# bf16 copies of the weights in a DRAM scratch, and projection work placed between the tasks of a decoder-layer kernel

## The chip, the cores and the metric

One Trainium2 chip, all 8 cores. Each core runs the same program on 2 of the 16 batch entries, with the whole set of weights in its own memory, and exchanges nothing with the others. The metric is the device time of the slowest core in microseconds.

## What is computed

One decoder layer on x of (16, 2048, 1024) in float32. Two mixers read one projection `W_in` (1024 x 2840); their outputs are joined, projected by `W_out` and added to x; a squared-ReLU feed-forward of width 4096 follows.

```python
proj = rms_norm(h, ln1) @ w_in              # q, kc, vc, ks, vs, kw, vw, gates, rq, rk, rv, rg
o_nsa = nsa_mixer(...)                      # 8 query heads, 2 kv groups, head dim 64
o_ret = retention_mixer(rq, rk, rv, rg)     # 4 heads, chunks of 128, gated by silu(rg)
h = h + concat([o_nsa, o_ret]) @ w_out
h = h + square(relu(rms_norm(h, ln2) @ w_up)) @ w_down
```

The sparse mixer adds three branches, each times a sigmoid gate: attention over compressed blocks (an MLP with `cmp_wk1` and `cmp_wv1` makes one key and value from 32 positions), attention over the 8 best blocks of 64 (chosen by the scores of the first branch), and a sliding window of 256.

## The kernel before

A core works through 8 chunks of 512 positions, 4 for each of its batch entries (`for b`, `for ci`). A chunk has these stages, in the order of the program:

1. **Projection.** 12 tasks (`tasks`), each 8 matmuls of 128x512 with `W_in` stationary, then for eight of them a norm: ScalarE squares the result (`sqb`), TensorE sums with `onesb`, ScalarE takes Ln and Exp (`rstd_t`), VectorE multiplies (`qnb`), TensorE rotates with `rt`, VectorE adds the rotary terms. The work is staggered in a loop over `k`: task k's matmuls, task k-1's norm, then what `fillers[k]` holds, then task k-2's rotation. VectorE can write only 64 of the 128 rows to their place in `QT`, `ksT`, `kwT`, `rqxT` or `rkT`; the other 64 go to `uptmp` and are moved down by a small SP DMA. `QT` is one tile to the dependence tracker, so VectorE's next write into it waits for the last such DMA. Tasks 0 to 3 use the weight item S0, 4 and 5 use S1, 6 and 7 S2, 8 to 11 S3. The function `after_kc` (after task 5) projects vc with S1, `kw_tile` (k = 8 to 11) projects vs, vw and the gates, `rv_tile` (k = 12, 13) rv with S4; all of them use one accumulator bank (`psC`), which ScalarE empties. Behind the loop 4 x 8 matmuls with S5 make rg, and ScalarE takes Silu of it into `rgs`.
2. **Compression** (items CK and CV), then **attention**: for each group g of 2, the compressed branch of 4 heads, the choice of blocks on VectorE (`mneg`), the window branch of 4 heads, the selected branch of 4 heads. Scores and the product with the values are pipelined two steps deep (`pipe_push`), and pieces of the retention mixer are put between (`next_piece`). Between window and selected branch the pipeline is flushed, 4 transposes turn `mneg`, and 4 ScalarE copies write it as rows 64 to 95 of the queries in `QT`, so that the score matmul adds the mask.
3. **Output projection** (O0, O1), norm, and **feed-forward**: 8 rounds of an up (U) and a down (D) item. The next chunk's x is loaded, normed and transposed inside it.

**Weights** don't stay on the core. They are float32 in DRAM and are brought in as 26 items of 1 MB (bf16) for each chunk, in a fixed list (`add_item`), into 4 slots `WS`, by `wget(idx)`, which issues up to item idx + 2. All go through the queue of POOL, whose DMAs can convert float32 to bf16. Item S1 is eight DMAs of 64 columns each into one slot; since the tracker sees one tile, each waits until the one ahead has landed. SP's queue carries x, the output and the small moves.

**Queues.** `dma()` waits on the issuing engine for the writer and the readers of its tiles, and for the DMA that used the same semaphore 12 DMAs earlier. At the start `setup_bias` loads `cmp_wk1` and `cmp_wv1` into WS and makes 64 tiny matmuls, the first that TensorE has; everything else on TensorE stands behind them.

Of the kernel before, what the change touches and what calls it, by code (L numbers as in the profile page):

```python
# [271 lines left out]
def build(NB=2, NCH=NCH_FULL, consts=None, tab_dt=F32, dbg=(), stage=99):  # L272
# [24 lines left out]
    with ExitStack() as es:  # L297
# [156 lines left out]
        for b in range(NB):  # L454
            for ci in range(NCH):
                key = (b, ci)
                d = {}
                d["S0"] = add_item([(lambda s: s.re("p (kc n) -> p kc n", kc=8), wsrc_cols(w_in_d, 0, 512))])
                parts = []
                for j, c0 in enumerate([512, 512, 576, 576, 640, 640, 704, 704]):  # L460
                    parts.append((lambda s, j=j: s.re("p (kc n) -> p kc n", kc=8)[:, :, j * 64:(j + 1) * 64],
                                  wsrc_cols(w_in_d, c0, c0 + 64)))
# [4 lines left out]
                d["S5"] = add_item([(lambda s: s.re("p (kc n) -> p kc n", kc=8), wsrc_cols(w_in_d, 2328, 2840))])
                d["CK"] = add_item([(lambda s: s.re("p (i m) -> p i m", i=16),
                                     V(wk1_d.ap.rearrange("(i p) m -> p i m", p=128), ()))])
# [722 lines left out]
```

How the kernel before makes its waits and increments, by code:

```python
    def _ticket(self, X, idx):  # L99
        k = bisect.bisect_left(X.tick_idx, idx)
        if k < len(X.tick_idx):
            return X.tick_val[k]
        assert X.last is not None and X.n - 1 >= idx
        X.count += 1
        X.last.then_inc(X.sem, 1)
        X.tick_idx.append(X.n - 1)
        X.tick_val.append(X.count)
        return X.count
# [1 line left out]
    def _wait(self, E, ref):  # L110
        if ref[0] == "dma":
            _, si, val = ref
            key = ("d", si)
            if E.seen.get(key, 0) >= val:
                return
            E.h.wait_ge(self.dsems[si][0], val)
            E.seen[key] = val
        else:
            _, xn, idx = ref
            X = self.E[xn]
            tk = self._ticket(X, idx)
            if E.seen.get(xn, 0) >= tk:
                return
            E.h.wait_ge(X.sem, tk)
            E.seen[xn] = tk
        self.nwaits += 1
# [50 lines left out]
    def dma(self, qn, out, in_, **kw):  # L177
# [1 line left out]
        if E.n > 0 and (not E.tick_idx or E.tick_idx[-1] < E.n - 1):  # L179
            self._ticket(E, E.n - 1)
        self._deps(E, [out], [in_])
        pl = self.dpool[qn]
        si = pl[self.dnext[qn] % len(pl)]
        self.dnext[qn] += 1
        sem, val = self.dsems[si]
        if val > 0:
            self._wait(E, ("dma", si, val))
        inst = E.h.dma_start(out=out.ap, in_=in_.ap, **kw)
        inst.then_inc(sem, 16)
        self.dsems[si][1] = val + 16
        E.last = inst
        E.n += 1
```

## Time and profile before

| | |
|---|---|
| median of 2 runs | 3838.25 us (3827.91 to 3848.59) |
| the profiled execution | 3745.28 us, span of its slowest core 3743.5 us |
| TensorE matmul busy | 2577.1 us (69%) |
| ScalarE, VectorE busy | 1518.1 us (41%), 1301.5 us (35%) |
| granted TensorE clock, mean of core 0 | 0.728 |
| weight queue (POOL), share of 16 DMA engines | 41.7%, 223.40 MB written |
| SP's queue | 4.4%, 54.42 MB |

The profiled execution is 93 us (2.4%) shorter than the median of the timed runs. Busy times are those of the slowest core; a share of the span is an average over stages that are limited by different things. The granted clock is given as a share of 2.4 GHz, or for one stretch as the mean of what it had there. DMA rates in the profile count the bytes written.

### The profile page before, as it was taken

To read this page: it belongs to the slowest core of one execution; us is meant where nothing else is said; L and a number is where in the kernel's file an instruction comes from. 1 tells how busy PE (TensorE), PEld (TensorE's weight loads), DVE (VectorE), ACT (ScalarE), POOL (GpSimd) and SP (SyncE) were. 2 spreads that over 40 slices of the span, in tenths; PEclk is the share of its full clock that TensorE was granted. 3 is DMA by queue.
4 is the path that set the end of the run, shared out by engine and by line. 5 is a ranking of instruction groups with operands and counts; after the bars stand their busy time and mean duration, and the time that the engine had idled before them with its cause. 6 is when DMAs were issued, how large, how long until landed. Compare 5 with 4: busy or idle time off the path is not lost.

```text
span 3743.5 us, 45351 instructions; the slowest of 8 cores (3702.6 to 3743.5 us)
## 1 busy us (share of the span) xinstructions
PE 2577.1 (69%) x14175; PEld 1224.7 (33%) x14336; DVE 1301.5 (35%) x3129; ACT 1518.1 (41%) x3177; POOL 241.8 (6%) x286
## 2 busy tenths in 40 slices
PE   1758956678556785566867587656867568675778
PEld 0323323333323332333323233323323233232333
DVE  2433343234422244222335334423334223342223
ACT  1353324542255433554324532354324553245542
POOL 2000010000100011000010001100010000100000
PEclk9757785589855898556987598756977559875579
DMA  7804774047810378200776067800776007770036
GB/s 114 117 6 62 114 121 66 6 72 136 130 24 6 62 127 135 39 6 15 127 131 90 6 106 135 121 6 13 128 123 99 6 1 118 126 117 1 1 56 125
DMA packets 285834, 280.71 MB, mean 75 GB/s; under 512 B 75232, under 2 KB 240224, under 8 KB 285344
## 3 DMA queue, kind: packets, MB, share of 16 engines
q0 software_dynamic: 265568, 223.40, 41.7%
q1 hardware_dynamic: 20032, 54.42, 4.4%
q8 instruction: 119, 1.95, 0.2%
q14 instruction: 115, 0.94, 0.1%
HBM read 477.05 MB, written 16.78 MB: 132 GB/s over the span
## 4 chain that ended last, share of the span: by engine, by line
PE 46%; ACT 18%; DMA 14%; issue 11%; DVE 9%; ACTq 1%; DVEq 0%; POOL 0%; POOLq 0%; SPq 0%
PE pb L500 45%; DMA sb_WS<-w_in 8%; ACT sb_PT L514 7%; DMA sb_WS<-w_up 5%; ACT sb_t L514 2%; ACT sb_tokb L514 2%; ACT L514 2%; DVE sb_T L517 2%; DVE sb_xh L517 2%; PE pb L503 2%; ACT sb_big4k L514 1%; ACT sb_QT L514 1%; DVE sb_o_nsa L517 1%; DVE sb_innb L517 1%; DVE sb_otmp L517 1%
## 5 line engine op out<-in xcount | busy, mean ns | idle before, releaser
L500 PE MATMUL pb<-sb_T,sb_WS 128*128 128x512 bf16 x2872 | 714.3, 403 | 221.9 <-DMA sb_WS<-w_in 172.1
L514 ACT ACTIVATE sb_PT<-pb 128x512 bf16<-128x512 f32 (+3 forms) x1056 | 493.6, 488 | 522.3 <-PE pb L500 508.1
L500 PE MATMUL pb<-sb_WS,sb_actT 128*128 128x512 bf16 x2015 | 505.6, 397 | 84.3 <-DVE sb_xh L517 74.0
L517 DVE TENSOR_TENSOR sb_xh<-sb_xh,pb 128x512 f32<-128x512 f32 x576 | 392.8, 687 | 455.1 <-PE pb L500 440.3
L500 PEld LDWEIGHTS pb<-sb_T,sb_WS 128*128 128x128 bf16 x2944 | 298.9, 102 | 605.3 <-issue 328.2
L500 PE MATMUL pb<-sb_QT,sb_ksT 96*128 96x512 bf16 x640 | 383.3, 616 | 66.0 <-ACT sb_QT L514 56.3
L500 PE MATMUL pb<-sb_vs_aug,sb_PT 128*128 128x65 bf16 x2176 | 238.8, 244 | 242.4 <-ACT sb_PT L514 228.1
L514 ACT ACTIVATE sb_relu_t<-pb 128x512 f32<-128x512 f32 x256 | 152.8, 597 | 615.2 <-PE pb L500 614.2
L500 PEld LDWEIGHTS pb<-sb_vs_aug,sb_PT 128*128 128x128 bf16 x2176 | 183.6, 131 | 463.1 <-issue 462.2
L500 PEld LDWEIGHTS pb<-sb_WS,sb_actT 128*128 128x128 bf16 x2048 | 193.8, 101 | 378.8 <-issue 213.4
L500 PE MATMUL pb<-sb_WS,sb_T 128*128 128x512 bf16 (+1 forms) x1519 | 277.2, 336 | 38.0 <-ACT sb_rv L514 20.8
L524 DVE TENSOR_SCALAR sb_rd<-pb 128x4 f32<-128x4 f32 x192 | 30.9, 161 | 605.7 <-PE pb L500 605.5
L500 PE MATMUL pb<-sb_vw_aug,sb_PT 128*128 128x65 bf16 x720 | 101.6, 243 | 158.7 <-ACT sb_PT L514 151.1
L514 ACT ACTIVATE sb_sqb<-pb 128x512 bf16<-128x512 f32 x64 | 37.9, 592 | 387.2 <-PE pb L500 387.2
L500 PEld LDWEIGHTS pb<-sb_WS,sb_T 128*128 128x128 bf16 x1536 | 131.7, 100 | 176.0 <-issue 73.5
L188 POOL DMA_DIRECT2D sb_WS<-w_up x64 | 58.9, 920 | 1861.7 <-PE pb L500 1861.7
L514 ACT ACT_TABLE_LOAD x105 | 134.7, 1283 | 99.7 <-DVE sb_ss L544 56.9
L514 ACT ACTIVATE sb_actT<-sb_relu_t 128x512 bf16<-128x512 f32 x256 | 161.2, 630 | 23.7 <-ACT sb_relu_t L514 0.4
L517 DVE TENSOR_TENSOR sb_T<-pb,sb_lnw 128x512 bf16<-128x512 bf16 x128 | 88.0, 690 | 202.1 <-PE pb L503 194.3
L500 PE MATMUL pb<-sb_trile,sb_ident 128*128 128x128 bf16 x512 | 154.1, 301 | 0.0
L500 PE MATMUL pb<-sb_QT,sb_kwT 64*128 64x384 bf16 (+1 forms) x352 | 139.2, 395 | 20.8 <-ACT sb_big4k L514 13.1
L503 PE MATMUL pb<-sb_ident,sb_tokb 128*128 128x128 bf16 x768 | 72.5, 259 | 110.0 <-DVE sb_T L517 46.6
(152 smaller groups left out, 2609.5 us busy)
## 6 DMA issues: line engine op xcount, KB each, us to landing
sb_WS<-w_up POOLq DMA_DIRECT2D x64, 1024.0 KB, 13.7
sb_WS<-w_down POOLq DMA_DIRECT2D x64, 1024.0 KB, 10.3
sb_WS<-w_in POOLq DMA_DIRECT2D x40, 1024.0 KB, 14.0
sb_xh<-x SPq DMA_DIRECT2D x8, 2048.0 KB, 8.8
sb_WS<-w_out POOLq DMA_DIRECT2D x16, 1024.0 KB, 13.4
out<-sb_xh SPq DMA_DIRECT2D x8, 2048.0 KB, 7.4
sb_big4k<-x SPq DMA_DIRECT2D x28, 512.0 KB, 4.9
sb_WS<-cmp_wk POOLq DMA_DIRECT2D x9, 1024.0 KB, 12.4
```

The source lines that it names most:

```text
L188: inst = E.h.dma_start(out=out.ap, in_=in_.ap, **kw)
L500: lambda h: h.matmul(out.ap, lhsT.ap, rhs.ap, start=start, stop=stop, skip_group_check=True))
L503: return op("pe", [out], [in_, idn], lambda h: h.transpose(out.ap, in_.ap, idn.ap))
L514: return op("act", outs, ins, lambda h: h.activation(out.ap, in_.ap, func, scale=sc, **kw))
L517: return op(eng, [out], [a, b], lambda h: h.tensor_tensor(out.ap, a.ap, b.ap, alu))
L524: return op("dve", [out], ins, lambda h: h.tensor_scalar(out.ap, a.ap, a1, a2, op0))
```

## The change

Right after the constants, POOL issues 60 DMAs from DRAM to DRAM that write bf16 copies of `w_in`, `cmp_wk1`, `cmp_wv1`, `w_out`, `w_up` and `w_down` into scratch tensors. Eight of the 60 fill `s1_t`, the columns of item S1 side by side, 64 columns each. All loads of items now read the copies, and are issued from SP instead of POOL; S1 is one DMA. S5 comes second in the list. The vc projection moves from behind task 5 to k = 6 and 7, the four rg tiles from behind the loop to k = 1 to 4. The mask's transposes and copies move from behind the window branch to the start of its fourth head, and the flush between window and selected branch goes. `setup_bias` still reads float32 through POOL.

```diff
+        def scratch(name, src_v, rows, cols, piece_rows):
+            t = nc.dram_tensor("scr_" + name, [rows, cols], BF16, kind="Internal").ap()
+            trs = []
+            for r0 in range(0, rows, piece_rows):
+                tr = Tr(f"scr_{name}_{r0}")
+                dma("pool", V(t[r0:r0 + piece_rows, :], (tr,)), V(src_v.ap[r0:r0 + piece_rows, :], ()))
+                trs.append(tr)
+            return V(t, trs)
+
+        w_in_b = scratch("w_in", w_in_d, D, 2840, 128)
+        s1_t = nc.dram_tensor("scr_s1", [D, 512], BF16, kind="Internal").ap()
+        s1_trs = []
+        for j, c0_ in enumerate([512, 512, 576, 576, 640, 640, 704, 704]):
+            tr = Tr(f"scr_s1_{j}")
+            dma("pool", V(s1_t[:, j * 64:(j + 1) * 64], (tr,)), V(w_in_d.ap[:, c0_:c0_ + 64], ()))
+            s1_trs.append(tr)
+        s1_b = V(s1_t, s1_trs)
+        wk1_b = scratch("wk1", wk1_d, 2048, 256, 512)
+        wv1_b = scratch("wv1", wv1_d, 2048, 256, 512)
+        w_out_b = scratch("w_out", w_out_d, D, D, 256)
+        w_up_b = scratch("w_up", w_up_d, D, 4096, 64)
+        w_down_b = scratch("w_down", w_down_d, 4096, D, 256)
...
-                d["S0"] = add_item([(lambda s: s.re("p (kc n) -> p kc n", kc=8), wsrc_cols(w_in_d, 0, 512))])
...
+                d["S0"] = add_item([(lambda s: s.re("p (kc n) -> p kc n", kc=8), wsrc_cols(w_in_b, 0, 512))])
+                d["S5"] = add_item([(lambda s: s.re("p (kc n) -> p kc n", kc=8), wsrc_cols(w_in_b, 2328, 2840))])
+                d["S1"] = add_item([(lambda s: s.re("p (kc n) -> p kc n", kc=8), wsrc_cols(s1_b, 0, 512))])
...
-                    dma("pool", viewfn(slot), src)
+                    dma("sp", viewfn(slot), src)
...
-                    tasks[-1]["after"] = after_kc
...
+                    def rg_tile(t_):
+                        s5_ = wget(wi["S5"]).re("p (kc n) -> p kc n", kc=8)
+                        pb = psC()
+                        for kc in range(8):
+                            mm(pb, xT[:, kc, t_ * 128:(t_ + 1) * 128], s5_[:, kc, :], start=(kc == 0), stop=(kc == 7))
+                        act(rgs[:, t_, :], pb, AF.Silu)
+
+                    for t_ in range(4):
+                        fillers[1 + t_] = [lambda t_=t_: rg_tile(t_)]
+                    fillers[6] = [lambda: vc_g(0)]
+                    fillers[7] = [lambda: vc_g(1)]
...
+                            if r == 3:
+                                emit_mask()
...
-                        pipe_flush()
-                        pb = psA()
-                        pbb = pb.bitcast(BF16)
```

In the first projection stage TensorE's rows read as follows before; `sb_T_0` with `sb_WS` last is a task's 8 matmuls, `sb_sqb` the sum of squares, `sb_qnb` the rotation. This is the piece from the first two tasks to the fourth:

```order
L500 MATMUL pb<-sb_T_0,sb_WS 128x512 x16
L500 MATMUL pb<-sb_sqb,sb_onesb 128x512
L500 MATMUL pb<-sb_T_0,sb_WS 128x512 x8
L500 MATMUL pb<-sb_sqb,sb_onesb 128x512
L500 MATMUL pb<-sb_qnb,sb_rt 128x512
L500 MATMUL pb<-sb_T_0,sb_WS 128x512 x8
L500 MATMUL pb<-sb_sqb,sb_onesb 128x512
```

And in the change, the same piece of TensorE's order, where `sb_WS,sb_T_0` is a tile of rg:

```order
L520 MATMUL pb<-sb_T_0,sb_WS 128x512 x16
L520 MATMUL pb<-sb_sqb,sb_onesb 128x512
L520 MATMUL pb<-sb_WS,sb_T_0 128x512 x8
L520 MATMUL pb<-sb_T_0,sb_WS 128x512 x8
L520 MATMUL pb<-sb_sqb,sb_onesb 128x512
L520 MATMUL pb<-sb_WS,sb_T_0 128x512 x8
L520 MATMUL pb<-sb_qnb,sb_rt 128x512
L520 MATMUL pb<-sb_T_0,sb_WS 128x512 x8
```

Each of k = 1 to 4 has gained 8 matmuls; on ScalarE a Silu (`sb_rgs`) now stands behind each Ln and Exp pair of these k.

SP's order at the boundary from one chunk to the next in the change, from the last feed-forward items:

```order
L188 DMA sb_WS<-scr_w_up 128x8x512
L188 DMA sb_WS<-scr_w_down 128x4x1024
L188 DMA sb_WS<-scr_w_in 128x8x512 x2
L188 DMA out<-sb_xh 128x4x1024
L188 DMA sb_xh<-x 128x4x1024
L188 DMA sb_WS<-scr_s 128x8x512
L188 DMA sb_WS<-scr_w_in 128x8x512
L188 DMA sb_QT<-sb_uptmp 64x512 x2
L188 DMA sb_WS<-scr_w_in 128x8x512
```

Before, the rows with `sb_WS` stood on POOL, and SP had only the store, the load of x and the small moves here. S1 (`scr_s`) now stands behind the store and the load of `xh`, and the first small moves into `QT` stand behind S1 and S2.

POOL's order at the start in the change, from the last constants to the last DMA it has at all:

```order
L188 DMA sb_wv<-cmp_wv 128x2x64
L188 DMA scr_w_in<-w_in 32x11360 x8
L188 DMA scr_s<-w_in 1024x64 x8
L188 DMA scr_wk<-cmp_wk 16x8192 x4
L188 DMA scr_wv<-cmp_wv 16x8192 x4
L188 DMA scr_w_out<-w_out 16x16384 x4
L188 DMA scr_w_up<-w_up 16x16384 x16
L188 DMA scr_w_down<-w_down 16x16384 x16
L188 DMA sb_ksT<-c_E 32x2048 x2
L188 DMA sb_WS<-cmp_wk 128x16x256
L188 DMA sb_WS<-cmp_wv 128x16x256
```

Before, `sb_ksT<-c_E` followed `sb_wv<-cmp_wv` at once. The two loads that TensorE's first matmuls need now stand behind all 60 conversions.

## Rows read from the trace of the kernel before

**Rows 1.** Span and granted clock by core.

```profile
core 0: 3743.5 us, clock 0.728
```

**Rows 2.** Waits: engine and line, what it waited for, us in total, times, longest.

```profile
PE pb L500 <- DMA sb_WS<-w_in: 172.1, 8, 24.8
...
PE pb L500 <- ACT sb_QT L514: 56.3, 16, 4.8
...
PE pb L500 <- DMA sb_WS<-cmp_wk: 46.8, 1, 46.8
...
PE pb L500 <- DMA sb_WS<-w_up: 15.3, 12, 2.6
```

**Rows 3.** Timeline, TensorE, two projection stages: start, us, what, [idle before, releaser].

```profile
92.74 3.49 PE L500 MATMUL pb<-sb_T,sb_WS 128*128 128x512 bf16 x8 [2.52 <-DMA sb_WS<-w_in]
...
481.17 3.62 PE L500 MATMUL pb<-sb_T,sb_WS 128*128 128x512 bf16 x15
...
495.42 0.38 PE L500 MATMUL pb<-sb_qnb,sb_rt 128*128 128x512 bf16 x1
520.56 3.57 PE L500 MATMUL pb<-sb_T,sb_WS 128*128 128x512 bf16 x8 [24.76 <-DMA sb_WS<-w_in]
...
566.24 7.07 PE L500 MATMUL pb<-sb_WS,sb_T 128*128 128x512 bf16 x32
```

**Rows 4.** Timeline, POOL and SP queues, the same stage.

```profile
474.01 0.87 POOL L188 DMA_DIRECT2D sb_WS<-w_in  x1 [14.58 <-PE pb L500]
...
513.87 3.50 POOL L188 DMA_DIRECT2D sb_WS<-w_in  x4 [2.93 <-DMA sb_WS<-w_in]
...
490.54 0.38 SPq L188 DMA_DIRECT2D sb_xh<-x  x1
```

**Rows 5.** Timeline, ScalarE, the same stage.

```profile
484.88 0.60 ACT L514 ACTIVATE sb_sqb<-pb 128x512 bf16<-128x512 f32 x1 [1.13 <-PE pb L500]
486.08 1.28 ACT L514 ACT_TABLE_LOAD   x1 [0.60 <-PE pb L500]
487.37 0.69 ACT L514 ACTIVATE sb_rstd_t<-pb,sb_epsb 128x512 f32<-128x512 f32 x1
488.15 0.63 ACT L514 ACTIVATE sb_rstd_t<-sb_rstd_t 128x512 f32<-128x512 f32 x1
```

**Rows 6.** Timeline, VectorE, the first chunk's projection stage.

```profile
105.25 0.68 DVE L517 TENSOR_TENSOR sb_QT<-sb_big4k,sb_t 64x512 bf16<-64x512 f32 x1 [4.33 <-DMA sb_QT<-sb_uptmp]
```

**Rows 7.** Timeline, the start, POOL and TensorE.

```profile
30.59 0.51 POOL L188 DMA_DIRECT2D sb_ksT<-c_E  x1 [20.22 <-DMA sb_ksT<-c_E]
...
46.84 0.99 PE L500 MATMUL pb<-sb_pek,sb_WS 128*128 128x1 bf16 x32 [46.84 <-DMA sb_WS<-cmp_wk]
```

**Rows 8.** Windows: span, busy and count by engine, granted clock, DMA share, GB/s written.

```profile
450.00:455.00 5.00, 5.00 (x21) 1.80 (x19) 3.42 (x6) 0.00 (x0) 0.00 (x0) 0.81 1.17 193
...
482.00:490.00 8.00, 5.05 (x22) 1.99 (x21) 2.50 (x10) 4.92 (x8) 0.87 (x1) 1.00 0.94 276
...
510.00:520.00 10.00, 0.00 (x0) 0.00 (x0) 0.00 (x0) 0.00 (x0) 4.38 (x5) 0.50 0.58 36
...
352.00:481.00 129.00, 118.11 (x450) 47.45 (x458) 48.59 (x79) 35.11 (x60) 11.56 (x14) 0.80 0.74 113
481.00:566.00 85.00, 45.42 (x256) 20.87 (x260) 39.10 (x65) 25.33 (x49) 11.03 (x12) 0.82 0.79 127
```

**Rows 9.** DMA issues: tile and source, queue, count, KB each, median us to landing.

```profile
sb_xh<-x SPq DMA_DIRECT2D x8, 2048.0 KB, 8.8
```

**Rows 10.** Timeline, TensorE, then ScalarE, from window to selected branch.

```profile
637.13 0.63 PE L503 MATMUL pb<-sb_ident,sb_mneg 128*96 128x128 bf16 x4 [0.37 <-DVE sb_rd L524]
642.17 1.44 PE L500 MATMUL pb<-sb_QT,sb_ksT 96*128 96x512 bf16 x3 [4.40 <-ACT sb_QT L514]
644.57 0.38 PE L500 MATMUL pb<-sb_vs_aug,sb_PT 128*128 128x65 bf16 x4 [0.96 <-ACT sb_PT L514]
...
639.40 2.62 ACT L514 ACTIVATE sb_QT<-pb 32x512 bf16<-32x512 bf16 x4
```

More of the change, by code:

```diff
@@ L468, in build @@
+                d["S1"] = add_item([(lambda s: s.re("p (kc n) -> p kc n", kc=8), wsrc_cols(s1_b, 0, 512))])
+                d["S2"] = add_item([(lambda s: s.re("p (kc n) -> p kc n", kc=8), wsrc_cols(w_in_b, 768, 1280))])
+                d["S3"] = add_item([(lambda s: s.re("p (kc n) -> p kc n", kc=8), wsrc_cols(w_in_b, 1304, 1816))])
+                d["S4"] = add_item([(lambda s: s.re("p (kc n) -> p kc n", kc=8), wsrc_cols(w_in_b, 1816, 2328))])
                 d["CK"] = add_item([(lambda s: s.re("p (i m) -> p i m", i=16),
[L469 removed]
+                                     V(wk1_b.ap.rearrange("(i p) m -> p i m", p=128), wk1_b.trs))])
@@ L635, in chunk_body, with vc_g @@
                         return
-                    def after_kc():
+                    def vc_g(g):
                         s1_ = wget(wi["S1"]).re("p (kc n) -> p kc n", kc=8)
-                        for g in range(2):
+                        if True:
                             pb = psC()
@@ L763, in chunk_body @@
                         return
-                    if stage < 1.6:
-                        return
-                    s5 = wget(wi["S5"]).re("p (kc n) -> p kc n", kc=8)
-                    for t_ in range(4):
-                        pb = psA()
-                        for kc in range(8):
-                            mm(pb, xT[:, kc, t_ * 128:(t_ + 1) * 128], s5[:, kc, :], start=(kc == 0), stop=(kc == 7))
-                        act(rgs[:, t_, :], pb, AF.Silu)
                     if stage < 3:
@@ L962, in chunk_body, with emit_mask @@
                         ts(mneg[:, :, 64:96], sctmp, -NEG, NEG, ALU.mult, ALU.add)
+                        def emit_mask(g=g):
+                            pb = psA()
+                            pbb = pb.bitcast(BF16)
+                            for qs in range(4):
+                                transpose(pbb[0:96, qs * 128:(qs + 1) * 128], mneg[:, qs, :], ident)
+                            for r_ in range(4):
+                                act(QT[64:96, g * 4 + r_, :], pbb[64:96, 0:512], AF.Copy)
                         for r in range(4):
@@ L1009, in chunk_body @@
                                 pipe_flush()
-                        pipe_flush()
-                        pb = psA()
-                        pbb = pb.bitcast(BF16)
-                        for qs in range(4):
-                            transpose(pbb[0:96, qs * 128:(qs + 1) * 128], mneg[:, qs, :], ident)
-                        for r in range(4):
-                            act(QT[64:96, g * 4 + r, :], pbb[64:96, 0:512], AF.Copy)
                         for r in range(4):
```

23 lines of the change are left out of this document (7 added, 16 removed).

## Prediction, made before the changed kernel was run

> **What bounds the kernel now.** I read the spans by core first [rows 1]: the slowest core takes 3743.5 us. Then the list of waits, since the change takes away waits of TensorE: it waits 172.1 us for `w_in`, 56.3 us for the mask in `QT`, 15.3 us for `w_up`, and 46.8 us at the start for `cmp_wk1` [rows 2]. The timeline of one chunk boundary tells what the first is made of. Task 4 starts at 520.56 after 24.76 us of waiting for S1 [rows 3]. POOL issued S1's first strip at 474.01 and its last after 513.87, each behind the landing of the one ahead [rows 4], while the DMA engines were 0.58 busy and wrote only 36 GB/s [rows 8]. So the wait is one of chained latencies. The first chunk's is 2.5 us [rows 3], which leaves about 24 us for each of the other seven. The feed-forward, 129 us in that chunk, is different: TensorE is 118 us busy in it at a granted clock of 0.80, between 1.2 and 2.4 GHz in the mean [rows 8]. Faster weights give nothing there. In the attention stage hardly a weight moves.
>
> **The start: a new cost.** TensorE's first matmuls wait for `cmp_wk1` until 46.84 [rows 7]. In the changed order that load stands behind `ksT`, and `ksT` behind 60 conversions. The queue serves in order: before, POOL stood 20.22 us until the first, small `ksT` load had landed behind the tables ahead of it, since the second waits for the first [rows 7]. So what the conversions last is put ahead of 46.84, and since ScalarE and VectorE start behind `setup_bias`, nothing covers it. The loss is the whole conversion.
>
> How long is that? The elements are 2.91 M (w_in), 0.52 M (S1), 1.05 M (wk1, wv1), 1.05 M (w_out), 8.39 M (w_up, w_down): 13.9 M, that is 55.7 MB read and 27.8 MB written. No row shows DRAM to DRAM. Converting loads wrote 193 GB/s in the best stretch; a float32 store of the output wrote 276 GB/s [rows 8].
> - Lower bound: the write to DRAM is free, 27.8 MB / 193 GB/s = 144 us.
> - Upper bound: conversion and a DRAM write add up, 144 + 27.8/276 = 144 + 101 = 245 us.
> - The S1 strips come on top, since their rows are short: at 36 GB/s, 10 us carried 2.75 strips of 131 KB in 5.8 us of the engines' time [rows 8], 2.1 us each, 8 x 2.1 = 17 us; twice that, 34 us, if a 128 B write costs double.
>
> The middle for the large part is 195. I go above it, since a DRAM copy reads and writes in one memory: 83.5 MB at the 2 x 193 = 386 GB/s that the best stretch read gives 216. With 17 for the strips: **233 us**. Ends: 161 and 279.
>
> The Trainium skill (HBM Reference, Specifications) gives about 358 GB/s of HBM for a core when its pair is also active; by that the conversion's 83.5 MB would take an estimated 233 us, and the start 250 with the strips. The trace's best stretch lies 8% above that figure, so I keep the trace's. The skill (DMA: Bandwidth & Descriptors, Specifications) also says that a transfer under 512 B does a read-modify-write, which speaks against the strips; no row here shows a short write to DRAM.
>
> **The projection stage.** Before, from 481.17 to the end of rg at 566.24 + 7.07 = 573.3 [rows 3], 92 us. What moves:
>
> *S1's wait.* S1 is one DMA, but on SP behind the store and the load of `xh`. The load is issued at 490.54, after the store has landed [rows 4], and takes 8.8 us to land [rows 9], so until 499.3 the queue is busy. 1 MB at the 276 GB/s of a plain copy [rows 8] is 3.8 us more: S1 is there at about 503.5, 17 us earlier than task 4's start at 520.56.
>
> *rg in k = 1 to 4.* Each gains 8 matmuls (1.8 us, from 7.07 for 32) on TensorE, which idles there, and on ScalarE a Silu. Silu and Ln are not in one table: before, a table was loaded ahead of the first Ln (486.08, 1.28 us) [rows 5]. Now ScalarE does in each k: square 0.60, table 1.28, Ln 0.69, Exp 0.63, table 1.28, Silu 0.60, that is 5.1 us against TensorE's 1.9 + 1.8 + 0.4 = 4.1. So k = 2, 3 and 4 start 5.1 us apart, the first after k = 1's Silu: k = 2 has its matmuls at 487.5 and its square behind Silu at 490.7; task 4 could start at about 499. It waits for S1 until 503.5. The table loads are thus nearly covered by S1's wait; without that cover they cost 3 us against before, where TensorE stood ready for task 4 at 495.8 [rows 3].
>
> *After task 4.* Before, 45.7 us pass from 520.56 to 566.24. Task 4 ran at 1.2 GHz after the wait (3.57 us for 8 matmuls against 1.89), 1.7 us of it. `vc` behind task 5 waits for its own bank twice and moves into gaps, 3 us. Against it stand the last Silu with its table, 2 us, and the small moves into `QT`: VectorE's write waits for them (4.33 us in the first chunk [rows 6]) and they now share a queue with S1, S2 and S3. I take 2 us. So 45 us, then compression starts at 503.5 + 45 = 548, less 2 for gaps that only S1 filled: 546.
>
> Saving per boundary 573.3 - 546 = **27 us**, seven times: 189. Ends: 20 (two of the three writes into `QT` wait 4 us longer, behind 1 MB on SP) and 34 (S1 hidden fully, 4.5 us more, and the table loads overlapped). In the first chunk the wait was 2.5 us and the rg tail is the same 7 us: 8 us.
>
> **The mask.** 16 times TensorE waits 3.5 us on average for the four copies [rows 2], 2.62 us of ScalarE work [rows 10]. The move doesn't hide them: the next score matmul, of the fourth head's window, reads `QT` too, which is one tile to the tracker, and TensorE stands as long as before. What goes is the drain and the refill around it: 0.37 ahead of the transposes and 0.96 behind the first scores [rows 10]. 16 x 1.3 = **21 us**; ends 0 and 56, the whole wait.
>
> **Other loads.** `w_up`'s 15.3 us of waits [rows 2] end with half the bytes to read: 12 us. SP's weight loads wait for slots at the places where POOL's did, and `big4k` loads stand between them; a slot comes free two items ahead, so no wait follows.
>
> **Sum.** Lost: 233. Saved: 189 + 8 + 21 + 12 = 230. Net +3 us on the profiled 3743.5. The median of the runs shown, 3838, lies 93 us above the profiled execution; I put the same net on it: 3841, rounded to **3840 us**.
>
> **Rivals.**
> *A. The start costs more than the chunks give.* One mechanism: a DRAM to DRAM copy that converts runs well below a load, because reads and writes meet in one memory and few long rows are in flight. For it: the plain store wrote 276 GB/s where converting loads read 386 [rows 8], so a write is dearer than a read. Against it: converting loads keep 16 engines busy at 386 GB/s read. It decides (slower by over 2%, 77 us) from a conversion of 307 us, that is under 96 GB/s written for the large part; at 80 GB/s it would be 348 + 17, and the time 3838 + 365 - 230 = 3973. Chance 0.14.
> *B. The start is cheap.* The conversion runs at the 193 GB/s of the best stretch, 161 us with the strips, a boundary gives 31 us and the mask 30: 161 - 217 - 8 - 30 - 12 = -106, 3732. For it: a copy that reads and writes may be bound by the engines alone. Against it: 8 cores do this at once from the first microsecond. Chance 0.13.
> *C. The projection stage gives half,* because SP's one queue puts its small moves behind weights and VectorE becomes the bound: 7 x 14 = 98, net +94 at the same start, 3932. Against it: VectorE is 39 us busy in 85 us of the stage [rows 8], so it takes long waits. Chance 0.06.
> *D. The forecast,* start and boundaries cancel: 0.67.
>
> About 2% is what a measurement of this kernel can tell from no change, 3761 to 3915. From the cases: faster 0.13 (B), within 2% 0.67 (D), slower 0.20 (A and C). The range takes the ends: start 161 to 279, boundaries 140 to 238, and cuts the corner where all ends meet: 3765 to 3935. The forecast's own range is 3790 to 3890.
>
> **What would show it.** In the profile after: TensorE's first matmul at about 280 us (46.8 + 233), and the DMA engines fully busy until then; table loads on ScalarE up by about 64, eight in each chunk; the w_in wait down from 172.1 to 7 x 4; each boundary's projection stage (store of the output to the first compression matmul) near 65 us instead of 92; the wait for `QT` still near 56; the feed-forward unchanged at its clock near 0.80. A first matmul before 200 or after 330 breaks the term for the start; a stage over 75 us breaks the boundary term; a wait for `QT` under 20 us in all breaks the reading of the tracker.

## The result, and the profile of the changed kernel

| | before | changed |
|---|---|---|
| median of all timed runs | 3747.53 us (3734.25 to 3848.59, 10 runs) | 3943.19 us (3827.73 to 4016.37, 11 runs) |
| the profiled execution | 3745.28 us | 3835.73 us |
| span of the slowest core | 3743.5 us | 3834.7 us |
| ratio to before | | **1.0231, 95% interval 1.0184 to 1.0278** |

The changed kernel is slower by 2.3%. The interval lies on both sides of 2%: that it is slower is clear, whether by more than 2% is not. In a part of the executions of either kernel one die is granted a lower clock, which the ratio leaves out and the two medians don't; without them the changed kernel takes 3828 to 3836 us and the one before 3734 to 3754. So my 3840 us lies beside the first of these ranges by luck: I had put my sum on a median of 3838 that was itself high. What I worked out was a difference of +3 us. The difference between the two profiled spans is +91.

By stages, each stage summed over the 8 chunks (start of the first projection, then first projection matmul, first compression matmul, first down-projection matmul, and so on, read from the timelines of TensorE):

| us | before | changed | difference | forecast |
|---|---|---|---|---|
| up to the first projection matmul | 76.1 | 333.7 | +257.6 | +233 |
| projection, chunk 1 | 74.4 | 69.6 | -4.8 | -8 |
| projection, chunks 2 to 8 | 636.8 | 485.4 | -151.4 | -189 |
| compression and attention | 1990.7 | 1991.7 | +1.0 | -21 |
| feed-forward | 957.4 | 946.5 | -10.9 | -12 |

The table is of the slowest core. Over all eight cores the projection stage of chunks 2 to 8 fell from 90.1 us in the mean (88.1 to 91.8) to 69.2 (68.8 to 69.5).

The start, POOL then TensorE in the changed kernel (start us, us, what, [idle before, releaser]), answers to [rows 7]:

```profile
290.79 0.50 POOL L188 DMA_DIRECT2D sb_ksT<-c_E  x1 [44.31 <-DMA sb_ksT<-c_E]
291.31 1.19 POOL L188 DMA_DIRECT2D sb_WS<-cmp_wk  x1
...
303.71 0.99 PE L520 MATMUL pb<-sb_pek,sb_WS 128*128 128x1 bf16 x32 [303.71 <-DMA sb_WS<-cmp_wk]
```

The small load of `ksT` now lands behind the copies, at 290.8 instead of 30.6, and TensorE begins 256.9 us later. The windows of that stretch (columns as in [rows 8]) tell the copies' rate; the second holds the eight strips of S1, which landed from 85.15 to 105.87:

```profile
30.00:50.00 20.00, 0.00 (x0) 0.00 (x0) 0.00 (x0) 0.00 (x0) 4.97 (x7) 1.00 1.02 111
50.00:115.00 65.00, 0.00 (x0) 0.00 (x0) 0.00 (x0) 0.00 (x0) 8.81 (x17) 1.00 1.09 106
130.00:200.00 70.00, 0.00 (x0) 0.00 (x0) 0.00 (x0) 0.00 (x0) 7.29 (x15) 1.00 0.99 109
```

All 16 engines are busy, and write 109 to 111 GB/s in the long rows, so they read twice that. TensorE's waits (total, times, longest) answer to [rows 2]:

```profile
PE pb L520 <- ACT sb_PT L534: 391.5, 319, 5.2
PE pb L520 <- DMA sb_WS<-cmp_wk: 303.7, 1, 303.7
PE pb L520 <- ACT sb_rstd_t L534: 93.4, 48, 3.6
PE pb L520 <- ACT sb_QT L534: 49.6, 16, 4.7
...
PE pb L520 <- DMA sb_WS<-scr_s: 3.6, 1, 3.6
```

The waits for `w_in` (172.1 us) and `w_up` (15.3) are gone. New is ScalarE's `rstd_t`, 48 waits, 93.4 us. TensorE and the SP queue at the first boundary show it, and answer to [rows 3, 4]; the two lines of TensorE behind them are of the fourth boundary:

```profile
729.77 3.62 PE L520 MATMUL pb<-sb_T,sb_WS 128*128 128x512 bf16 x16
...
737.91 0.38 PE L520 MATMUL pb<-sb_sqb,sb_onesb 128*128 128x512 bf16 x1
741.91 1.89 PE L520 MATMUL pb<-sb_WS,sb_T 128*128 128x512 bf16 x8 [3.62 <-ACT sb_rstd_t L534]
...
748.57 1.89 PE L520 MATMUL pb<-sb_WS,sb_T 128*128 128x512 bf16 x8 [2.61 <-ACT sb_rstd_t L534]
...
754.22 3.27 PE L520 MATMUL pb<-sb_T,sb_WS 128*128 128x512 bf16 x8 [3.55 <-DMA sb_WS<-scr_s]
...
730.81 0.38 SPq L188 DMA_DIRECT2D out<-sb_xh  x1
738.93 0.37 SPq L188 DMA_DIRECT2D sb_xh<-x  x1
739.40 0.45 SPq L188 DMA_DIRECT2D sb_WS<-scr_s  x1
```

```profile
2099.49 3.62 PE L520 MATMUL pb<-sb_T,sb_WS 128*128 128x512 bf16 x16
...
2121.91 1.89 PE L520 MATMUL pb<-sb_T,sb_WS 128*128 128x512 bf16 x8
```

`scr_s` is S1. At the first boundary task 4 starts with it 24.45 us after the stage began (forecast 22.3), behind the 2 MB load of `xh` that was issued 0.47 us ahead of it. This is the only wait for S1 in the whole list above. At the six later boundaries S1 lands 21.1 to 22.6 us after the stage began, and task 4 starts at 22.4 to 25.2 us, as at 2121.91 (22.42), without a wait for it (0.14 us at the second). What holds TensorE up to there is ScalarE, the answer to [rows 5]:

```profile
738.70 0.60 ACT L534 ACTIVATE sb_rgs<-pb 128x512 bf16<-128x512 f32 x1
739.19 0.59 ACT L534 ACTIVATE sb_sqb<-pb 128x512 bf16<-128x512 f32 x1
739.79 1.28 ACT L534 ACT_TABLE_LOAD   x1
741.08 0.69 ACT L534 ACTIVATE sb_rstd_t<-pb,sb_epsb 128x512 f32<-128x512 f32 x1
741.86 0.63 ACT L534 ACTIVATE sb_rstd_t<-sb_rstd_t 128x512 f32<-128x512 f32 x1
743.88 1.28 ACT L534 ACT_TABLE_LOAD   x1 [1.39 <-PE pb L520]
745.18 0.60 ACT L534 ACTIVATE sb_rgs<-pb 128x512 bf16<-128x512 f32 x1
745.84 0.60 ACT L534 ACTIVATE sb_sqb<-pb 128x512 bf16<-128x512 f32 x1
746.44 1.28 ACT L534 ACT_TABLE_LOAD   x1
```

From one table load behind `sqb` to the next are 6.65 us (739.79 to 746.44), not the 5.1 of my sum, although every duration in it was right. The missing 1.5 us is that TensorE and ScalarE take turns. A tile of rg needs the one bank of `psC`, which the last Silu left at 739.30 (738.70 + 0.60), but its matmuls start at 741.91, right behind the end of Ln (741.08 + 0.69). By the tracker's code a wait for a ScalarE instruction is put on the next later one that carries a step of the semaphore, and here that is the Ln of the same k, a square and a table load further on. Then ScalarE stands until the 8 matmuls are done (1.39 us).

### The profile page after: what moved, and what is told of

Same layout as the page of the kernel before. It is cut to its first block, busy times and chain, and to the rows that moved or that the text cites. A ratio compares the mean times of both kernels' runs of the same rounds, so it can differ in the third digit from the quotient of the medians.

```text
span 3834.7 us, 45588 instructions; the slowest of 8 cores (3808.7 to 3834.7 us)
## 1 busy us (share of the span) xinstructions
PE 2592.6 (68%) x14336; PEld 1221.7 (32%) x14336; DVE 1303.6 (34%) x3129; ACT 1603.8 (42%) x3241; POOL 43.2 (1%) x82
## 3 DMA queue, kind: packets, MB, share of 16 engines
q1 hardware_dynamic: 195392, 272.53, 22.4%
## 4 chain that ended last, share of the span: by engine, by line
PE 51%; ACT 20%; issue 10%; DVE 10%; DMA 7%; another core or an unknown queue 2%; DVEq 1%; ACTq 1%; POOL 0%; SPq 0%; POOLq 0%
PE pb L520 49%; ACT sb_PT L534 7%; ACT L534 3%; ACT sb_tokb L534 2%; ACT sb_t L534 2%; DVE sb_xh L537 2%; DVE sb_T L537 2%; PE pb L523 1%; DMA scr_w_up<-w_up 1%; DMA scr_w_in<-w_in 1%; DMA sb_ksT<-c_E 1%; ACT sb_big4k L534 1%; ACT sb_QT L534 1%; ACT sb_rstd_t L534 1%
## 5 line engine op out<-in xcount | busy, mean ns | idle before, releaser
L520 PE MATMUL pb<-sb_T,sb_WS 128*128 128x512 bf16 x2944 | 695.6, 393 | 27.2 <-DVE sb_T L537 13.9
L520 PE MATMUL pb<-sb_WS,sb_actT 128*128 128x512 bf16 x2048 | 524.5, 407 | 76.6 <-DVE sb_xh L537 67.8
L520 PE MATMUL pb<-sb_WS,sb_T 128*128 128x512 bf16 (+1 forms) x1536 | 293.9, 345 | 112.7 <-ACT sb_rstd_t L534 78.5
L520 PE MATMUL pb<-sb_QT,sb_kwT 64*128 64x384 bf16 (+1 forms) x352 | 138.8, 394 | 70.6 <-ACT sb_QT L534 49.6
L537 DVE TENSOR_TENSOR sb_T<-pb,sb_lnw 128x512 bf16<-128x512 bf16 x128 | 88.1, 690 | 193.9 <-PE pb L523 186.6
L523 PE MATMUL pb<-sb_ident,sb_tokb 128*128 128x128 bf16 x768 | 73.0, 260 | 116.5 <-DVE sb_T L537 53.5
L520 PEld LDWEIGHTS pb<-sb_vw_aug,sb_PT 128*128 128x128 bf16 x720 | 70.2, 129 | 186.6 <-issue 186.6
```

The costliest lines, as they stand in the source:

```text
L520: lambda h: h.matmul(out.ap, lhsT.ap, rhs.ap, start=start, stop=stop, skip_group_check=True))
L523: return op("pe", [out], [in_, idn], lambda h: h.transpose(out.ap, in_.ap, idn.ap))
L537: return op(eng, [out], [a, b], lambda h: h.tensor_tensor(out.ap, a.ap, b.ap, alu))
```

## The experiments

Times are medians of all executions; ratios are to the kernel before on the same chip, formed as in the table above. "Stage" is the projection stage of the slowest core, averaged over chunks 2 to 8 where no chunk is named. In the edits, `run_conv` issues the copies that `scratch` has only noted down, and an item's number `k` counts 26 for each chunk.

### Where the start went: the copies behind the loads

```diff
@@ scratch()
-                dma("pool", V(t[r0:r0 + piece_rows, :], (tr,)), V(src_v.ap[r0:r0 + piece_rows, :], ()))
+                conv.setdefault(name, []).append((V(t[...], (tr,)), V(src_v.ap[...], ())))
@@
         setup_bias()
+        run_conv("w_in", "s1", "wk1", "wv1", "w_out", "w_up", "w_down")
```

> The changed kernel with one thing moved: the loads of ksT and of setup_bias are issued on POOL ahead of the 60 conversions instead of behind them. Theory 1 (the whole start loss of 257 us is a place in one queue: TensorE's first matmul at 303.7 instead of 46.8): the first setup matmul comes back to about 47 us; the first projection then waits only for the w_in conversions, which took some 54 us at 107 GB/s in the changed kernel's trace, so it starts near 110 to 120 us instead of 333.7, and the kernel takes 3835 - 219 = about 3616 us. Rival (the conversions cost the same wherever they stand, since the first chunk's loads and small moves now compete with them): first projection near 115 but the first chunk longer by 50 us or more, total above 3670.

Measured: 3786.56 us, ratio 1.0123 (1.0091 to 1.0155). The first matmul came at 46.33, as before the change, and the gain was 44 us of an expected 220. SP's loads and TensorE of chunk 1:

```profile
107.13 1.59 SPq L188 DMA_DIRECT2D sb_WS<-scr_w_in  x2
135.14 57.98 SPq L188 DMA_DIRECT2D sb_WS<-scr_s  x1
...
204.38 4.64 PE L527 MATMUL pb<-sb_T,sb_WS 128*128 128x512 bf16 x15 [129.34 <-issue]
```

The first of the two 1 MB loads, issued at 107.13, is used at 204: 97 us, where its median in the changed kernel is 6.7. The rows in flight beside it are copies of 32 and 64 KB as read (with S1's strips up to 135). The two queues between 140 and 200 us, POOL's first (packets, MB, share of the 16 engines):

```profile
q0 software_dynamic: 420, 6.49, 99.1%
q1 hardware_dynamic: 148, 0.15, 1.5%
```

SP's loads got 0.15 of 6.64 MB. A packet of SP's queue carried 1 KB in the mean, one of POOL's 15 KB, and 216 of the 568 are under 512 B, so that the rest of POOL's are near the 32 KB that a row of these copies writes. The Trainium skill (DMA: Bandwidth & Descriptors, Queues, rings and completion order) states that a DMA engine goes round between the queues that have work, a packet at a time. The trace agrees: turns that are equal in packets and so unequal in bytes leave SP this little. The next run varies the length of the rows.

```diff
+        w_in_b, w_in_t = scratch_cols("w_in", w_in_d, D, 2840, [(0, D, a, a + 512) for a in (0, 768, 1304, 1816, 2328)])
...
+        run_conv(("w_in", 0, 0), ("w_in", 0, 2328), "s1", ("w_in", 0, 768), ...)
+        for f in range(8):
+            run_conv(("w_up", 0, f * 512), ("w_down", f * 512, 0), ("w_down", f * 512, 512))
```

> The kernel with the setup loads first, with one more thing changed: w_in, w_out, w_up and w_down are copied item by item in the order of use, in rows of 512 columns (2 KB read, 1 KB written each) instead of in whole rows that merge into runs of 45 to 64 KB; a load waits for the copy of its own item only. There, SP's loads of S0 and S5 were issued at 107 us, when w_in was copied, but S0 was used only at 204.4, and S1 came at 308 (the projection stage of the first chunk took 174.7 us), while POOL's copies went on. Theory 1 (SP's short descriptors take turns with POOL's very long ones on each DMA engine): with equal rows S0 lands within 15 us of its issue, the first projection starts near 80 to 90 us and that stage takes under 100 us; total about 3600 us. Rival (the loads wait because the copies take the memory's whole rate, whatever the rows): S0 still needs 50 us or more beside the copies, total stays over 3700.

Measured: 3723.43 us, ratio 0.993 (0.9893 to 0.9967).

```profile
66.19 10.18 SPq L188 DMA_DIRECT2D sb_WS<-scr_w_in  x2
...
121.01 48.72 SPq L188 DMA_DIRECT2D sb_QT<-sb_uptmp  x2
...
81.76 5.61 PE L539 MATMUL pb<-sb_T,sb_WS 128*128 128x512 bf16 x16 [7.95 <-DMA sb_WS<-scr_w_in]
...
148.67 3.57 PE L539 MATMUL pb<-sb_T,sb_WS 128*128 128x512 bf16 x8 [38.50 <-DMA sb_WS<-scr_s]
```

With rows of 2 KB and a dependency for each item the first load is used 15.6 us after its issue (66.19 to 81.76), so the length of the copies' rows and what the load waited for decide over those 97 us; the run changes both at once and does not part them. It doesn't rid the queue of long rows either, since `cmp_wk1` and `cmp_wv1` are still copied in rows of 32 KB: S1, issued beside them at 108.43, took 40 us to land. The total went the rival's way: two small moves into `QT` occupy the queue for 48.72 us, S1 lands 38.5 us late, chunk 1's projection takes 172.4 us (69.6 in the changed kernel) and its attention 245.8 (193.8). Copies beside a stage that loads weights cost that stage most of what the start had saved.

### What a copy costs, by itself

```diff
+        seg([(WS[i], V(R(w_up_d.ap, i, 128), ())) for i in range(4)])
+        seg([(V(R(db, i, 128), (Tr(f"b{i}"),)), WS[i % 4]) for i in range(8)])
+        seg([(V(R(dc, i, 64), (Tr(f"c{i}"),)), V(R(w_up_d.ap, i, 64), ())) for i in range(16)])
+        seg([(V(R(df, i, 64), (Tr(f"f{i}"),)), V(R(w_up_d.ap, i, 64), ())) for i in range(8)])
+        seg([(V(R(de, i, 128), (Tr(f"e{i}"),)), V(R(db, i, 128), ())) for i in range(8)])
         setup_bias()
```

> The kernel before, with extra transfers ahead of setup_bias that compute nothing, each group behind the landing of the one ahead, all on POOL and on all cores at once: 4 converting loads of 1 MB written from DRAM to the core; 8 stores of 1 MB bf16 to DRAM; 16 converting copies DRAM to DRAM of 0.5 MB written, as in the change; 8 float32 copies DRAM to DRAM of 1 MB; 8 bf16 copies DRAM to DRAM of 1 MB. Theory 1 (a copy is bound by the sum of what it reads and writes in DRAM, 330 GB/s as the change's 110 GB/s written shows): the plain copies write 165 GB/s, converting loads 165 to 190, stores 250 or more. Rival (a copy in long rows keeps too little in flight, or converting is slow): the plain float32 copies write 110 to 130 GB/s too, or the bf16 copies differ from the float32 ones.

Each `seg` waits for the one ahead. The windows are, in order, the converting load, the bf16 store, and from DRAM to DRAM the converting copy, the float32 copy and the bf16 copy:

```profile
33.00:61.00 28.00, 0.00 (x0) 0.00 (x0) 0.00 (x0) 0.00 (x0) 0.27 (x1) 1.00 0.96 150
63.00:87.00 24.00, 0.00 (x0) 0.00 (x0) 0.00 (x0) 0.00 (x0) 3.07 (x6) 1.00 0.97 349
90.00:165.00 75.00, 0.00 (x0) 0.00 (x0) 0.00 (x0) 0.00 (x0) 5.33 (x12) 1.00 0.98 112
166.00:216.00 50.00, 0.00 (x0) 0.00 (x0) 0.00 (x0) 0.00 (x0) 3.25 (x7) 1.00 0.94 168
218.00:262.00 44.00, 0.00 (x0) 0.00 (x0) 0.00 (x0) 0.00 (x0) 5.30 (x9) 1.00 0.98 167
```

Read and written together the three copies move 3 x 112 = 336, 2 x 168 = 336 and 2 x 167 = 334 GB/s, whatever their types. A copy is bound by that sum, with the 8 cores at it at once, and conversion costs nothing of its own. That the bound is the memory and not the engines is argued only: the converting load takes 300 + 150 = 450 GB/s through the same engines, of which 300 touch DRAM. A run on one core, which would part the two, was not made. The load's 150 GB/s over 28 us is also what converting loads sustain; the 193 of [rows 8] was a stretch of 5 us.

### S1 alone

Before, with 1 MB copied: S1's columns, issued in chunk 1's attention, read from chunk 2 on as one DMA on POOL. All else stays float32.

```diff
+                if key != (0, 0):
+                    parts = [(lambda s: s.re("p (kc n) -> p kc n", kc=8), wsrc_cols(s1_b, 0, 512))]
                 d["S1"] = add_item(parts)
@@
+                    if b == 0 and ci == 0:
+                        for o_, i_ in s1_pairs:
+                            dma("pool", o_, i_)
```

> The kernel before with one part of the change alone: only the 512 columns of item S1 are copied (1 MB of bf16, during the first chunk's attention), and S1 is one DMA on POOL from the second chunk on. No other copy, no filler, no mask move, weights stay float32 on POOL. Theory 1 (the gain per chunk is S1's chained strips and almost nothing else): the wait of 24.8 us goes wholly, since S1 isn't behind the store and the load of x on POOL; the projection stage falls from 91.8 to about 66 us, 7 x 26 = 182, so 3744 - 182 = about 3562 us, faster than the changed kernel with a free start. Rival (bf16 items and fillers carry most of the 22 us per chunk): S1 lands late, behind other float32 loads, the stage stays over 78 us and the time over 3640 us.

Measured: 3706.16 us median of 5 (3639.31 to 3745.82), too far apart for a ratio; span of the profiled execution 3637.8 us. S1's wait went, but the stage took 77.2 us, not the expected 66 to 70. VectorE shows why:

```profile
499.74 0.68 DVE L525 TENSOR_TENSOR sb_QT<-sb_big4k,sb_t 64x512 bf16<-64x512 f32 x1 [13.37 <-DMA sb_QT<-sb_uptmp]
...
483.61 0.38 SPq L188 DMA_DIRECT2D sb_xh<-x  x1
484.18 27.82 SPq L188 DMA_DIRECT2D sb_QT<-sb_uptmp  x4
```

The small moves stand behind 2 MB of x, as S1 did in the changed kernel. That load isn't needed before the output projection:

```diff
@@ start of the chunk
+                    if not prefetched[0]:
                         dma("sp", xh, V(x_d.ap[b, t0:t0 + CH, :]...))
@@ behind the projection stage
+                    if prefetched[0]:
+                        dma("sp", xh, V(x_d.ap[b, t0:t0 + CH, :]...))
```

> The kernel with only S1 copied, with one more thing changed: the load of the next x into xh is issued behind the projection stage instead of ahead of it. With only S1 copied the stage fell to 77 us and not to 66, since VectorE waited 13.4 us for the first small move into QT: SP stood behind the store's landing and the load of x. Theory 1: that wait goes, the stage falls to 66 to 70 us, 7 x 9 = 63 us less, about 3575 us, with float32 weights and no copy of them but S1. Rival (float32 loads of 2 MB each delay the small moves anyway): the stage stays over 75 us and the time over 3625.

Measured: **3601.03 us, ratio 0.9616 (0.9577 to 0.9656)**, stage 69.6 us. One copied MB and one moved load take the projection stage as far as the whole change did (69.3 us), and nothing is lost at the start.

### The parts of the change, each undone or mended

*rg back behind the loop, S5 fifth again:*

```diff
-                    for t_ in range(4):
-                        fillers[1 + t_] = [lambda t_=t_: rg_tile(t_)]
@@ behind the loop
+                    for t_ in range(4): ...   # as before
```

> The changed kernel with the four rg tiles back behind the loop and S5 back at its place in the list. In the changed kernel TensorE waits 93 us in all for Ln and Exp in the projection stage, with 64 more table loads of 1.28 us. Theory 1 (the table loads eat what the filler gives): the stage, 69.4 us on average after the change, moves by less than 4 us, since S1 lands at the same time and the tail of 7 us is paid for by the missing table loads; total 3835 within 25 us. Rival (the filler is worth its 7 us per chunk): 3835 + 56 = 3890 us.

Measured: 3799.46 us, ratio 1.0167 (1.0139 to 1.0196); stage 69.6 us against 69.3, and over all eight cores 68.0 us (66.6 to 69.7) against 69.2. The fillers gave nothing and cost about 1 us a chunk. (The profiled span is 36.6 us shorter; 14 of it are chunk 1's feed-forward at a granted clock of 0.94 instead of 0.79, and by the medians of the second die, 3811.3 and 3793.2 us, 18 remain.) Here S1 is second in the list again and has landed before the stage begins, and task 4 starts 12.8 to 15.06 us into it, mostly at 15.05, 7.4 us earlier than with the fillers. What takes the time back is a load that nobody waits for directly: the small moves stand behind the 2 MB of `xh`, VectorE behind the moves, and TensorE behind VectorE, 25 us into chunk 3's stage:

```profile
1152.20 0.38 PE L520 MATMUL pb<-sb_qnb,sb_rt 128*128 128x512 bf16 x1 [4.13 <-DVE sb_t L537]
```

*The load of `xh` late, fillers kept:*

> The changed kernel, with the load of the next xh moved behind the projection stage on SP, so that S1 stands right behind the store of the output. The changed kernel's stage was 69.3 us in the mean (chunks 2 to 8) and its profiled span 3834.7 us; TensorE waited 3.55 us for S1 at one boundary and ran the next matmuls at 1.2 GHz. Theory 1, the 2 MB load of xh is what S1 waits behind: the wait for S1 and the slow matmuls go (3.55 + 1.4 us), a stage takes about 65 us, the start stays near 304 us, and the kernel comes to 3800 us. Theory 2, the tiles of rg between the tasks cost two table loads in each k and S1's wait only covered them (a step of k took 6.6 us where 5.1 were forecast): with S1 early TensorE waits for ScalarE's Ln and Exp instead, the stage stays at 68 to 69 us and the kernel at 3825 to 3835.

Measured: 3824.47 us, ratio 1.0225 (1.0188 to 1.0261). TensorE, first boundary (the stage begins at 708.32), task 4 first:

```profile
730.75 1.89 PE L520 MATMUL pb<-sb_T,sb_WS 128*128 128x512 bf16 x8
...
735.46 1.89 PE L520 MATMUL pb<-sb_WS,sb_T 128*128 128x512 bf16 x8 [2.61 <-ACT sb_rstd_t L534]
```

S1 has landed 12 to 15 us after the stage began, the one wait for it is gone, task 4's matmuls take 1.89 us, and the stage takes 67.9 us: 1.4 less, not 4 (over eight cores 68.4 against 69.2, 0.8 less). Task 4 starts at 22.43 us, where it stood at most boundaries of the changed kernel as well, and the waits for `rstd_t` are 93.4 us as ever. So with the fillers TensorE isn't held up by S1 but by the steps of 6.65 us, and these also hide the load of `xh`.

*Mask and flush back in their old place:*

```diff
-                            if r == 3:
-                                emit_mask()
@@ behind the window branch
+                        pipe_flush()
+                        emit_mask()
```

> The changed kernel with the mask's transposes and copies and the flush back between window and selected branch. Forecast's term: the move was worth 21 us (16 x 1.3), so this should take 3835 + 21 = 3856. The traces speak for another: the attention stage took 234.6 us before and 235.4 after in the second chunk, 299.5 and 300.1 in the fourth, so by them it is worth nothing and this takes 3835 within 8 us, each attention stage within 1 us.

Measured: 3826.72 us, ratio 1.0212 (1.0162 to 1.0262). The attention stages sum to 1993.9 us against 1991.7 on the slowest core (2.6 of it in chunk 3 alone), and to 1992.0 against 1991.6 in the mean of eight cores: the move is worth 0 to 2 us. Its waits beside the changed kernel's, which are shown above:

```profile
PE pb L520 <- ACT sb_PT L534: 398.2, 335, 5.2
...
PE pb L520 <- ACT sb_QT L534: 55.9, 16, 4.5
PE pb L520 <- ACT sb_t L534: 9.9, 20, 2.3
```

The move took 6.3 us from the wait for `QT` and 6.7 from that for `PT`, and added 6.2 to the wait for `t` (16.1 in the changed kernel). Some 7 us of waits went, and at most 2 us of time; where the rest stays is open.

### Copies under the attention stage

*Chunk 1 float32 for its first ten items, all 60 copies issued at its attention:*

```diff
+                    if b == 0 and ci == 0:
+                        run_conv("w_up", "w_down", "w_in", "s1", "wk1", "wv1", "w_out")
@@ wget
-                    dma("sp", viewfn(slot), src)
+                    dma("pool" if k < 10 else "sp", viewfn(slot), src)
```

> The changed kernel, but the first chunk reads its projection, compression and output weights as float32 through POOL, as the kernel before did, and the conversions are issued behind the first chunk's compression, w_up and w_down first. In the attention stage hardly a weight moves, 195 us in that chunk; the feed-forward of the first chunk needs w_up's copy 200 us after the conversions start (76 us at 110 GB/s), w_down's a round later. Theory 1: nothing waits, the start is that of the kernel before (46.8 us), and the whole time is 3835 - 257 = about 3578 us. Rival: the feed-forward or the second chunk's projection waits for copies (253 us of them against 195 us of attention and 133 us of feed-forward), and part of the cost returns as a wait: over 3600 us.

Measured: 3642.91 us, ratio 0.974 (0.9712 to 0.9768).

```profile
371.90 9.01 PE L549 MATMUL pb<-sb_T,sb_WS 128*128 128x512 bf16 x32 [52.38 <-DMA sb_WS<-scr_w_up]
```

The copies need 250 us of the queue and the stage has 195; the first feed-forward reads the copies and waits 81.6 us for them, which is the miss.

*Two chunks float32, copies in two attention stages; `rg`, mask and `xh` as in the mended kernels above:*

```diff
+                    if b == 0 and ci == 0:
+                        run_conv("s1", "w_up", "w_down")
+                    if b == 0 and ci == 1:
+                        run_conv("w_in", "wk1", "wv1", "w_out")
@@ wget
-                    dma("sp", viewfn(slot), src)
+                    dma("pool" if k < 52 else "sp", viewfn(slot), src)
```

> All weights copied, but nowhere on the path: chunks 1 and 2 read float32 through POOL (S1 of chunk 2 its copy); S1, w_up and w_down are copied in the attention of chunk 1 (17 + 77 + 77 us in a stage of 195), the other 11 MB in the attention of chunk 2; from chunk 3 on every item is a bf16 load from SP. rg stands behind the loop, the mask in its old place, the load of xh behind the projection. What this has over the kernel that copies S1 alone is what the copies of the other items are worth. Theory 1, they are worth almost nothing, since S1 was the only item that TensorE waited for (w_up 15 us in all): chunks 3 to 8 take 0 to 3 us less each, in projection (69.5 to 67) and feed-forward (118 to 117), and the kernel comes to 3590 us, 0 to 20 us under the other. Theory 2, half the bytes read let every stage run faster: 5 us or more in each of six chunks, 3565 us or less. Theory 3, copies beside the attention still stand in front of something (O0 behind them on POOL): above 3620 us, with TensorE waiting for w_out or w_up in chunk 1 or 2.

For comparison the kernel with S1 alone ran on the same chip again:

> The same kernel as s1_x_late, on the same chip as the next one, to compare with it: float32 weights, only S1's 1 MB copied, load of xh late. 3601 us as before, within 10 us; stages of 69.5 us in chunks 2 to 8.

Measured: 3569.03 us, ratio 0.9557 (0.9503 to 0.9612), and 3596.17 us, ratio 0.9619 (0.9595 to 0.9642). The stage of chunks 3 to 8 is 64.2 us here and 70.1 there. I had allowed 0 to 3 us; it is 5.9, though in neither does TensorE wait for a weight of the stage. The two kernels also differ in the place of the vc projection; in the waits that about cancels (1.5 us a chunk for `vcw` there, 2.2 for `rstd_t` here), but no run undoes it alone. The small moves tell the likely cause, first this kernel, then S1 alone (queue, count, KB each, median us to landing):

```profile
sb_QT<-sb_uptmp SPq DMA_DIRECT2D x32, 64.0 KB, 1.9
```

```profile
sb_QT<-sb_uptmp SPq DMA_DIRECT2D x32, 64.0 KB, 4.4
```

TensorE in the latter's chunk 3:

```profile
1383.77 0.58 PE L508 MATMUL pb<-sb_qnb,sb_rt 128*128 128x512 bf16 x1 [4.80 <-DVE sb_t L525]
```

Beside float32 loads a 64 KB move takes 4.4 us, VectorE waits for it before its next write into `QT`, and TensorE for VectorE: 60.9 us of waits for `sb_t` in all, 29.4 with bf16 loads. And against the 67.9 us of the changed kernel with `xh` late, which has bf16 loads and the fillers, 64.2 says that the fillers *cost* 3.7 us a chunk once the load of `xh` is out of the way (4.4 in the mean of eight cores, 68.4 against 64.1). (The two differ in the mask's place as well, which lies outside this stage.)

In chunk 1 this kernel's attention took 213.3 us, with one wait of 19.0 us for `w_up`, whose load stood behind the copies on POOL until 289.81 and 316.89. So `w_down`'s copy went to chunk 2:

```diff
-                        run_conv("s1", "w_up", "w_down")
+                        run_conv("s1", "w_up")
...
-                        run_conv("w_in", "wk1", "wv1", "w_out")
+                        run_conv("w_in", "wk1", "wv1", "w_out", "w_down")
```

> two_chunks with the copy of w_down (77 us of the queue) moved from chunk 1's attention to chunk 2's: 17 + 77 us of copies in a stage of 195 us, then 77 + 100 in one of 235. In two_chunks the loads of the first w_up items stood behind the copies on POOL until 289.81 and 316.89, TensorE waited 19.0 + 2.6 us for them and chunk 1's attention took 213.3 us. If that queue was the cause, attention of chunk 1 takes 194 to 196 us, no wait for w_up or w_in above 3 us is left in chunks 1 to 3, chunk 2 is unchanged (236.5 us), and the kernel comes to 3548 us (3569 less 21). If the copies slow the stage by their traffic, chunk 1 keeps half of it and chunk 2 takes over the rest: 3565 us.

Measured: 3563.86 us median of 7 (fastest 3544.36), **ratio 0.9486 (0.9451 to 0.9521)**. Attention of chunk 1 took 194.2 us and of chunk 2 234.9: the queue was the cause, not the traffic. That no wait for `w_up` above 3 us would be left did not come true: one of 8.4 us stands in chunk 2's feed-forward, which took 130.2 us on the slowest core and 123.8 to 139.3 on the eight (116.5 to 121.3 before). With the copy of `w_down` still in chunk 1 it was 123.6 to 127.8. Why is open. This is the fastest version found, 5.1% under the kernel before.

## Why the forecast was wrong where it was

*The start* (forecast 233, measured 257). Position in the queue, the missing cover and the order of what lands were right. The term mis-sized is the large part: 216 us from a sum of 386 GB/s read and written, where copies run at 330 to 336 (3 x 110 to 3 x 112). The 216 even held the bytes of S1 (8 us of it), for which 17 were then added again. At 110 GB/s the 26.8 MB without S1 take 243 us, and the 1 MB of strips took about 12, not 17 (65 us at 106 GB/s are 6.9 MB, of which the 5.8 MB in long rows take 53). The step that failed is the choice of 386: it is what a converting load showed in a 5 us window whose writes go to the core's own memory, and the run of single transfers gave such loads 300 over 28 us. Rival A's mechanism, that a copy pays for its reads and its writes in one sum, was real, but its price did not reach the 307 us from which it would decide. By the Trainium skill's figure (HBM Reference, Specifications, about 358 GB/s) I had estimated 250; that was nearer, and the figure lies 7% above what the copies reached.

*The boundaries* (forecast 27 each, measured 151.4 / 7 = 21.6). A stage took 91.0 us before, not 92, and 69.3 after, not 65. S1's arrival was right to about 2 us (it lands 21.1 to 24.3 us into the stage, forecast 22.3), but what held task 4 was not S1: TensorE waited for it at one of seven boundaries. What was left out is that TensorE and ScalarE take turns, by a wait that the tracker puts on the wrong side of Ln: a step of k is 6.65 us, not 5.1, so that task 4 comes at 22.4 us at the earliest, not at the 18 that I gave it without S1. That this is also S1's forecast arrival is chance. The step that failed is the sentence that the table loads are nearly covered by S1's wait and would cost 3 us without it: with the fillers task 4 comes 7.4 us later (22.43 for 15.05), S1 late or not. At the start of task 4 the sum was off by about 1 us, and behind it by 3: 46.0 us passed to compression, for 45 less 2. At the first boundary the matmuls around S1 ran at 3.27 and 3.45 us per 8 for 1.89, at 1.2 GHz, where I had struck that off. What the fillers do cover is the load of `xh`: with it in front of the small moves they are worth 0.3 us (69.3 against 69.6; over eight cores they cost 1.1), with it out of the way they cost 3.7 (67.9 against 64.2; 4.4). The count of table loads rose from 105 to 169, by the 64 that were forecast. Whether a tile placed ahead of the norm in k, where its wait would not fall behind Ln, makes the fillers pay was not tried.

*The mask* (forecast 21, measured 0 to 2). That `QT` is waited for as before was right (56.3 to 49.6). The 1.3 us of drain and refill per group were read off correctly, but most of them were not time that TensorE could win: a part came back as 6.2 us more of waits for `t`. Why no more than 2 us were won is not shown.

*Other loads* (12) and the first chunk (8) came to 10.9 and 4.8. The feed-forward's clock near 0.80 held for the profiled core in its first chunk only (0.79, then 0.93 to 0.97 in the next four; before, too, it was 0.80 and then 0.96 and 0.92), so [rows 8] had shown me an exception.

*The sum.* Saved 166 for 230, lost 257 for 233: +91 for +3. Case C gave nearly that net (+94), but by boundaries of 14 us, which they were not; what happened is my own case with every term missed to the same side, just inside the range's upper end of 97 us over its base. That the measured time lies in the range is thus luck, not a reading that held. A sum in which two terms of 230 cancel deserved less than 0.67 on "within 2%". And the median that I started from was no sound base: the profiled execution was.

## What to carry to other kernels

Price a one-time copy from DRAM to DRAM by the sum of bytes read and written, and put it where the queue and the DMA engines lie idle, here under the attention stage: at the front of a queue the same bytes cost 257 us, under attention nothing in that stage (194.2 and 234.9 us for 195.8 and 234.6). Before making every load cheaper, ask which single load is waited for and what else stands in front of it: 1 MB copied and one load of x moved gave 3.8% of the 5.1% found. When two parts of a change bear on one stage, undo each with the other absent as well: the fillers seemed free only while the load of `xh` stood in front of the small moves.

## What the runs showed that I had not expected

A load of 1 MB beside copies of long rows took 97 us instead of 7, and 15.6 beside copies of 2 KB rows; between 140 and 200 us its queue got 2% of the bytes. Moves of 64 KB into `QT` took 4.4 to 5.0 us in the median beside converting loads and 1.9 beside bf16 loads, though no edit had touched the moves. And in one execution cores 0 and 1 ran the first feed-forward at a granted clock of 0.80 and 0.79 and the other six at 0.93 to 0.95, at equal work; core 1, then core 4, of the changed kernel:

```profile
600.00:725.00 125.00, 117.44 (x451) 46.80 (x450) 47.03 (x77) 35.11 (x60) 0.00 (x0) 0.79 0.41 117
```

```profile
600.00:725.00 125.00, 109.73 (x489) 46.46 (x487) 50.13 (x87) 43.87 (x71) 0.00 (x0) 0.94 0.52 145
```

The one has done 451 matmuls in that window and the other 489; the stage took 132.9 us instead of some 119. The kernel before shows the same in its first feed-forward (0.80, 135.1 us), so it is not the change's, but it puts 14 us into a comparison of two spans.
